# Three reorderings in the turns of a chunked delta rule

### Which function is being tuned?

```python
def step(S, inp):
    r_t, w_t, k_t, v_t, kk_t, b_t = inp
    sa = jnp.einsum('bhvk,bhk->bhv', S, kk_t)
    S = S * w_t[:, :, None, :] - sa[..., None] * b_t[:, :, None, :] + v_t[..., None] * k_t[:, :, None, :]
    return S, jnp.einsum('bhvk,bhk->bhv', S, r_t)

S_fin, ys = lax.scan(step, wkv0.astype(f32), seq)
...
y = (y - m) * lax.rsqrt(var + GN_EPS) * gn_g + gn_b
y = y + jnp.sum(rh * kh * r_k.astype(f32), -1, keepdims=True) * vh
out = (y.reshape(B, T, D).astype(x.dtype) * jax.nn.silu(g)) @ w_out
```

### What was edited?

Three reorderings, each within one engine's program; no operation is added, dropped or resized, and all waits stay.

- TensorE: the products of the new state (`make_s`, chunk i-1) are issued ahead of the first level of chunk i instead of behind it.
- VectorE: the gate of chunk i-2 (`gate_y`) stands ahead of the widening of chunk i's diagonal blocks (`widen_blocks`) instead of behind it.
- VectorE: the sum of the diagonal of chunk i+1 (`sum_blocks`) stands ahead of the state's addition of chunk i-1 (`add_state`) instead of behind it.

```diff
@@ TensorE
+                    if 0 <= behind < SAMPLE:
+                        make_s(behind)
                     if 0 <= i < SAMPLE:
                         wait_for_values(i)
                         make_lm(i, 0, lambda pair: begin_z(i, pair))
                         grow(i, 0)
-                    if 0 <= behind < SAMPLE:
-                        make_s(behind)
                     if live(front):
                         turn_rows(front)
@@ VectorE
                     if live(i):
                         solve_columns(i, range(4, 7))
-                        widen_blocks(i)
                     if behind == SAMPLE:
                         keep_plain_u()
                     if live(i - 2):
                         gate_y(i - 2)
+                    if live(i):
+                        widen_blocks(i)
                     if live(front):
                         mask_grams(front, 1, 0)
@@ VectorE
                     if 0 <= i < SAMPLE:
                         add_grown(i, 0)
+                    if live(front):
+                        sum_blocks(front)
                     if 0 <= behind < SAMPLE:
                         add_state(behind)
-                    if live(front):
-                        sum_blocks(front)
                     if 0 <= behind < SAMPLE:
                         invert_root(behind)
```

### What did one profiled run look like?

One profiled execution on the slowest core, in us unless ns is written; L12 is line 12 of the kernel. 1 busy time (PEld: TensorE's weight loads), 2 busy tenths in 40 slices (PEclk: granted clock), 3 DMA queues, 4 the chain that ended last, 5 costly groups with the idle time before them and its releaser, 6 DMA issues. The chain is left out here.

```text
span 1418.8 us, 33174 instructions
## 1 busy us (share of the span) xinstructions
PE 1350.9 (95%) x13730; PEld 1192.5 (84%) x13730; DVE 775.1 (55%) x1577; ACT 632.2 (45%) x1484; POOL 237.3 (17%) x331
## 2 busy tenths in 40 slices
PE   7999999999999999999999899999999998998997
PEld 7989999888899978888888488899999997665885
DVE  6737434677771058898878654721121213775445
ACT  6725445778762124454444532421111134886224
POOL 0000000000000047676756200000001000213000
PEclk9999999999999989899988999999999999999999
DMA  6723313467679154566754481052234265330202
GB/s 215 221 67 69 107 62 114 117 176 220 192 209 270 65 124 100 122 143 139 158 130 92 130 303 45 1 202 90 87 98 111 62 162 183 93 110 24 91 39 88
DMA packets 265271, 178.44 MB, mean 126 GB/s; under 512 B 169599, under 2 KB 239167, under 8 KB 264207
## 3 DMA queue, kind: packets, MB, share of 16 engines
q1 hardware_dynamic: 233159, 161.37, 39.9%
q10 hardware_dynamic: 31968, 15.04, 3.7%
HBM read 116.21 MB, written 60.46 MB: 125 GB/s over the span
## 5 line engine op out<-in xcount | busy, mean ns | idle before, releaser
L369 PE MATMUL mix_acc<-mix_high,mix_w_high 128*128 128x364 f32 (+1 forms) x768 | 179.1, 342 | 12.5 <-ACT mix_high L435 10.1
L369 PE MATMUL mix_acc<-mix_low,mix_w_high 128*128 128x364 f32 (+1 forms) x768 | 172.2, 333 | 0.6 <-DVE mix_low L589 0.6
L369 PE MATMUL mix_acc<-mix_high,mix_w_low 128*128 128x364 f32 (+1 forms) x768 | 171.5, 332 | 0.0
L369 PEld LDWEIGHTS mix_acc<-mix_high,mix_w_high 128*128 128x128 f32 x768 | 130.8, 190 | 31.7 <-issue 28.4
L369 PEld LDWEIGHTS mix_acc<-mix_high,mix_w_low 128*128 128x128 f32 x768 | 134.6, 190 | 0.0
L369 PEld LDWEIGHTS mix_acc<-mix_low,mix_w_high 128*128 128x128 f32 x768 | 133.5, 190 | 1.2 <-DVE mix_low L589 0.9
L603 DVE TENSOR_TENSOR mix_w_low<-mix_wt,mix_w_high 128x1024 fp32r<-128x1024 f32 x32 | 39.2, 1225 | 127.0 <-ACT mix_w_high L441 126.7
L1611 PE MATMUL out_acc<-qkvg_room_r_high,qkvg_room_w_high 128*128 128x364 f32 (+1 forms) x320 | 106.5, 333 | 1.8 <-DVE qkvg_room_w_low L1962 1.8
L1611 PE MATMUL out_acc<-qkvg_room_r_low,qkvg_room_w_high 128*128 128x364 f32 (+1 forms) x320 | 105.8, 331 | 0.0
L1611 PE MATMUL out_acc<-qkvg_room_r_high,qkvg_room_w_low 128*128 128x364 f32 (+1 forms) x320 | 105.7, 330 | 0.0
L455 ACT ACTIVATE mix_out<-mix_acc 128x364 f32<-128x364 f32 (+1 forms) x96 | 38.3, 472 | 145.8 <-PE mix_acc L369 145.7
(11 more groups left out here) (286 smaller groups left out, 3130.2 us busy)
## 6 DMA issues: line engine op xcount, KB each, us to landing
mix_wt<-in_w_in SPq DMA_DIRECT2D x32, 512.0 KB, 4.5
qkvg_room_wt<-in_w_att SPq DMA_DIRECT2D x20, 512.0 KB, 3.8
delta_bk<-scr_bk SPq DMA_DIRECT2D x68, 128.0 KB, 3.5
delta_kr<-scr_kr SPq DMA_DIRECT2D x17, 512.0 KB, 6.6
scr_kr<-mix_outs SPq DMA_DIRECT2D x16, 512.0 KB, 3.7
scr_bk<-mix_outs SPq DMA_DIRECT2D x16, 512.0 KB, 4.6
early_xpad<-in_xpad SPq DMA_DIRECT2D x8, 548.5 KB, 8.5
scr_xg<-early_xs SPq DMA_DIRECT2D x8, 544.0 KB, 3.0
```

What stands on the lines that cost most here:

```text
L369: mm = pe.matmul(acc[:, s, k, 0:width], w[:, s, d, :], r[:, d, n0:n0 + width], start=d == 0 and q == 0, stop=d == DT - 1 and q == 2)
```

### How long did it take before?

| | before |
|---|---|
| median of 3 runs (lowest to highest) | 1421.38 us (1421.08 to 1422.29) |
| profiled execution: its time, its span | 1420.59 us, 1418.8 us |
| busy over the span: TensorE, VectorE, ScalarE, GpSimd | 95%, 55%, 45%, 17% |
| state addition (L1508): 16 times, first and last start | 537.1 us, 787.3 us |
| three of its starts in a row | 621.96, 638.11, 656.11 us |
| stretch 540 to 600 us: VectorE, GpSimd busy; granted TensorE clock | 50.84 us, 43.79 us; 0.91 |
| stretch 626.9 to 635.0 us: granted TensorE clock | 1.00 |
| stretch 643.1 to 651.1 us: granted TensorE clock | 0.63 |

### Faster or slower?

The edit cost 1.7% of the run time.

The changed kernel took 1447.14 us (median of 4 runs, 1440.37 to 1454.59) against 1421.84 us before on the same occasion: a ratio of 1.017, with a 95% interval of 1.0138 to 1.0202. It is slower by about 25 us. The profiled execution of the changed kernel took 1454.59 us, with a span of 1452.8 us; it is the slowest of the four, so its excess of 34 us over the trace before is larger than the median's.

What follows compares the result with a forecast made beforehand. It took the delta rule's turns as paced by no engine alone, with VectorE busy nearly all the time. A loss of 0.5 us less a return of 0.25 us, over 16 turns, gave 4 us: 1425.5 us, range 1415 to 1435.

Steps and rivals of the forecast that it cites:

- busy nearly all the time: Delta rule's seventeen turns: no engine sets the pace alone; VectorE is busy in program order, short hand-overs fill its gaps.
- make the first level, and ScalarE's copy of the lower blocks behind it, late by 0.65 to 1.1 us: Delta rule's turns: gate delays the first level about 0.65 us, state's products by roughly 1.1 us where widening takes 0.69.
- The transposition behind the widening, which the gate was to delay by 0.65 us: Gate of 0.65 us ahead of the widening: the transposition that ended at 633.76 would end near 634.4.
- VectorE would wait 0.4 to 0.85 us a turn for the diagonal of the next chunk: VectorE's sum, now first, waits 0.4 to 0.85 us for GpSimd's delayed diagonal; taken as 0.5 us lost a turn.
- the earlier sum returns some of VectorE's wait for the spread: Sum ahead of the addition brings picked rows up to 0.65 us earlier, against 6.3 us waited; return 0.25 us a turn.
- a net loss of 0.25 us a turn from the order: Delta rule's turns: loss of 0.5 us against return of 0.25 us a turn; 16 times 0.25 is 4 us.
- the right side: Whole kernel: slower, chance 0.52, against 0.27 faster and 0.21 within 0.2%.
- The granted clock, which fell in some turns, may move either way by some us: Whole kernel: the granted clock, fallen in some turns, may shift the time either way by some us; no direction given.

### Why the forecast had the side right and the size wrong

The main cause of the measured 1.7%: moving the state's products ahead of the first level took 1.15 us of TensorE's work out of the stretch in which TensorE later waits for ScalarE's copy of the second level, and with that stretch thinly filled the granted clock fell from 2.4 to 1.2 GHz in 12 of the first 14 turns (from one state addition to the next), against 4 before. Between the first and the last state addition the granted clock went from 0.92 to 0.78 and the time from 250.2 to 279.6 us. With the products alone put back the kernel took 1.0027 of the time before, instead of 1.0170. Adding 32 unread products of the same shape at the place that the products had left, and mending nothing else, brought the clock to 0.95 and the kernel from 1.7% to 0.66% above the kernel before; the same products placed earlier in the turn left the clock at 0.77 and the kernel 3.0% slower than before.

The forecast was 1425.5 us, a loss of 4 us with a range to 1435 us; the loss was about 25 us. It looked at VectorE as the engine that is "busy nearly all the time". Between the first and the last state addition before the change VectorE was busy 210.6 of 250.2 us and TensorE 232.6, so it was TensorE's speed that had more to say. Point by point:

- That the gate ahead of the widening, and the products ahead of the first level, make the first level, and ScalarE's copy of the lower blocks behind it, late by 0.65 to 1.1 us: the copy was late, by a little less, and in most turns by the products alone. It began 3.36 us after the start of y's last products in the median of the turns, 2.78 us before the change; in five of the six turns in which the widening had taken about 1.3 us, it had already stood at 3.2 to 3.4 us. The transposition behind the widening, which the gate was to delay by 0.65 us, ended 1.13 us after that start in the median of the first 14 turns, against 1.30 us before. What held the first level was the state's products: they ended 2.08 us after that start in most turns, and the first level began with their end.
- That VectorE would wait 0.4 to 0.85 us a turn for the diagonal of the next chunk: it did, 9.2 us in 13 waits, 0.7 us each. But this was not a loss of time. With the sum put back behind the addition the wait fell to 1.9 us, and the kernel still took 1.0194 of the time before.
- That the earlier sum returns some of VectorE's wait for the spread, the product that hands the picked rows to the solve: the wait went from 6.3 to 4.0 us, and was 6.0 us with the sum put back.
- The sum of these, a net loss of 0.25 us a turn from the order: this step failed, and the turns at full clock speak for the opposite sign. There a turn of the changed order takes 15.5 us where the old one took 16.3 us on average, and with two unread products added per turn in both kernels the turns at full clock took 16.9 us in the changed order and 17.2 us in the old. The order looks like a gain of some tenths of a microsecond a turn. So the forecast had the right side by luck: the loss that it counted does not show in these turns, and the one that came stood in its sum with no size.
- "The granted clock, which fell in some turns, may move either way by some us": this is the step that decided, and it was left without a size or a direction. By the estimate below it cost some 40 us more than in the kernel before. The trace before had what was needed: a turn with a fall took 18.00 us instead of 16.15, and the clock had fallen at about 642 us, behind a stretch in which TensorE was thinly filled ahead of the spread (the first two of these windows of 1 us in the kernel before, with the length, then busy time and instructions of TensorE, its weight load, VectorE, ScalarE and GpSimd, granted clock, DMA share, GB/s). The products stood in the 6 us ahead of that point, and the change was about to take them further away.

```profile
639.50:640.50 1.00, 0.61 (x22) 0.50 (x18) 0.97 (x5) 0.63 (x2) 0.67 (x2) 1.00 0.75 171
640.50:641.50 1.00, 0.79 (x8) 0.40 (x10) 0.34 (x2) 0.00 (x0) 1.00 (x2) 1.00 0.95 213
641.50:642.50 1.00, 1.00 (x42) 0.96 (x44) 0.85 (x5) 0.61 (x3) 1.00 (x2) 0.84 0.60 127
642.50:643.50 1.00, 1.00 (x25) 1.00 (x24) 0.90 (x5) 0.50 (x1) 1.00 (x2) 0.50 0.96 206
```

How the terms add up, an estimate from the profiled executions: in the first 14 turns the changed kernel took 266.0 us and the kernel before 235.1 us. Had all its turns run at the 15.55 us of its two turns at full clock, the changed kernel would have taken 217.7 us; the clock thus cost it 48 us, 4 us in each of 12 turns. The same account gives the kernel before 7 us, 1.8 us in each of 4 turns over 16.27 us, and the order a gain of 10 us (14 times 0.72). 48 less 7 less 10 is the difference of 31 us. The gain rests on two turns, so it is the least sure of the three terms. And not all of the 48 us is the clock's: in two of the 12 turns VectorE's widening took 2.40 us instead of 0.68, 1.7 us longer each, beside an instruction of GpSimd. This comes with the gate's move, since in the kernel before no widening took over 1.33 us, and the forecast had no term for it.

The Trainium skill, "TensorE: Matmul & The Clock Gate", section "A second HAM failure mode: psum-queue depth-cycling", tells of a kernel in which short idle spells between groups of matmuls made the clock swing between its two rates. The trace here agrees: in one turn of the changed kernel the clock fell between 655.5 and 656.0 us, after idle spells of 0.57 us and less, with TensorE busy 0.86 of the microsecond from 653 us and 0.43 of the one from 654 us.

The table of the same page of the Trainium skill, under "Why this matters for your kernels", ties a throughput drop to long idle gaps between bursts of matmuls. Here no gap was longer than about 0.6 us in the 3 us ahead of that fall, so for this kernel the measurement decides: the clock fell without a long gap.

What stays open: what exactly in that stretch the chip reacts to. The runs show that work there holds the clock and work earlier in the turn does not, not which measure of the work counts. Nor do they show why, with the products put back and gate and sum still moved, the clock fell in 7 of the first 14 turns, against 4 before. No run put the gate back alone, so what its move costs and gains by itself is not shown.

### What carries over to other kernels?

Where TensorE runs many small products between waits, a reordering is to be judged by where it leaves TensorE thinly filled, not only by what becomes ready when: a reordering whose turns at full clock were 0.7 us shorter lost about 4 us a turn to the clock in 12 of 14 turns. Look at the granted clock turn by turn before and after, and compare turns at the same clock before blaming an order. A few unread products at the thin place are a cheap test: if added work makes the kernel faster, and the granted clock rises with it, as from 0.78 to 0.95 here, the clock was the cost.

### What did the runs show of the hardware that was not expected?

Added work can be free, or better: two unread products per turn in the kernel before made a turn at full clock longer, 17.2 against 16.3 us, and left the kernel at 0.9993 of its time (0.9960 to 1.0027), since the clock then stayed at 1.00 between the first and the last state addition. In the changed kernel the same two products took the time from 1.0170 to 1.0083 of the time before.

VectorE's widening of the blocks, 0.68 us alone, took 2.40 us in two turns of the changed kernel, beside GpSimd's scaling of the keys; the first of them (VectorE's line of the timeline, then GpSimd's):

```profile
684.85 2.40 DVE L1483 TENSOR_TENSOR delta_inv<-delta_solved,delta_block_mask 128x512 f32<-128x512 f32 x1
```

```profile
684.79 1.91 POOL L1002 TENSOR_TENSOR delta_bk<-delta_bk,all_ends 128x1024 f32<-128x1024 f32 x1 [1.17 <-PE delta_gram L1100]
```

GpSimd began 0.06 us earlier and ended at 686.70 us; VectorE ended 0.55 us later, as if it had started its own 0.68 us only near GpSimd's end. In the turn at 667 us the widening began first, took 0.68 us, and GpSimd started at 667.99 us. The Trainium skill, "SBUF — State Buffer", section "SBUF: two separate sides", says that the port pair that the two engines share is locked for a whole instruction by whichever starts first, and that the other one waits; a VectorE instruction with two SBUF inputs against a GpSimd one that reads SBUF is such a case. The two turns agree with that.
